# Three tiles per row behind each norm, with the rows' sum of squares after the last tile

### What does this kernel compute?

```python
def rms_norm(x, w):
    xf = x.astype(F32)
    y = xf * lax.rsqrt(jnp.mean(xf * xf, axis=-1, keepdims=True) + EPS)
    return (y * w.astype(F32)).astype(x.dtype)
...
        x = x + rms_norm(m, norm_w[layer, 1])
        f, buf = conv_ffn(rms_norm(x, norm_w[layer, 2]), conv_states[layer], ffn_w_in[layer],
                          ffn_conv_w[layer], ffn_conv_b[layer], ffn_w_out[layer])
        new_conv.append(buf)
        x = x + rms_norm(f, norm_w[layer, 3])
...
def conv_ffn(h, buf, w_in, conv_w, conv_b, w_out):
    L = h.shape[1]
    u = h @ w_in
    ext = jnp.concatenate([buf.astype(u.dtype), u], axis=1)
    c = conv_b
    for j in range(CONV_K):
        c = c + conv_w[j] * ext[:, j:j + L]
    gate, up = jnp.split(c, 2, axis=-1)
    y = (jax.nn.silu(gate) * up) @ w_out
    return y, ext[:, L:]
```

### Which lines change?

For the down projection and both feed-forward networks a new order `gemm_rows` takes the place of `gemm_first`: the first eight rows for tiles 0, 1 and 2 row by row, then for tile 3; rows 8 to 13 of tile 0, then of tile 1; rows 14 and 15 of both; the second halves of tiles 2 and 3; and last the matmul of the sum of squares. Each tile's bank is waited for at its own first product. In the norm, VectorE makes the low parts of the group before ahead of the addition into X instead of behind it, and the weights of chunk 4 are split behind row 11 instead of row 10. The start of the kernel keeps `gemm_first`, with the sum's matmul in its old place.

```diff
--- before.py
+++ after.py
@@ -192,7 +192,7 @@
         STAT = 5
         SUMS = KT.bit_length() - 1
         AHEAD = 3
-        EARLY = [{}, {10: 4, 13: 5}, {10: 4, 13: 5}, {10: 4, 13: 5}]
+        EARLY = [{}, {11: 4, 13: 5}, {11: 4, 13: 5}, {11: 4, 13: 5}]
         assert KT == 2 ** SUMS
         IN = "hgrn_in"
         block = None
@@ -274,8 +274,6 @@
 
             a0, a1 = Chunk(phase, 0, 0), Chunk(phase, 0, 1)
             for ch in (a0, a1):
-                if phase != IN:
-                    pe.wait_ge(evacuated, tile_number(phase, 0, ch.tile) - 3)
                 pe.wait_ge(lo_done, ch.number + 1)
             for kk in range(a0.units):
                 pe.wait_ge(h_ready, KT * s + kk + 1)
@@ -286,8 +284,40 @@
             for k in range(2, 8):
                 gemm_chunk(pe, phase, 0, k, H_HI, H_LO, KT, (h_ready, KT * s) if k == 4 else None)
                 if k == 6:
-                    pe.wait_ge(x_summed, SUMS * (s + 1))
-                    pe.matmul(psum[STAT][:, 0:T], ones[:], ssx[:], start=True, stop=True).then_inc(n_sum, 1)
+                    row_sums(pe, s)
...
+        def row_sums(pe, s):
+            pe.wait_ge(x_summed, SUMS * (s + 1))
+            pe.matmul(psum[STAT][:, 0:T], ones[:], ssx[:], start=True, stop=True).then_inc(n_sum, 1)
...
+        def gemm_rows(pe, phase, s):
...
+            def some(rows, ks):
+                for kk in rows:
+                    pe.wait_ge(h_ready, KT * s + kk + 1)
+                    for k in ks:
+                        ch = Chunk(phase, 0, k)
+                        if kk == 0:
+                            pe.wait_ge(evacuated, tile_number(phase, 0, ch.tile) - 3)
+                        if kk == ch.start:
+                            pe.wait_ge(lo_done, ch.number + 1)
+                        mm = product(pe, psum[ch.tile][:, 0:T], ch, kk - ch.start, H_HI[:, kk, :], H_LO[:, kk, :],
+                                     kk == 0, kk == KT - 1)
+                        if kk == ch.start + ch.units - 1:
+                            mm.then_inc(chunk_done, 1)
+            some(range(0, UNITS), (0, 1, 2))
+            some(range(0, UNITS), (3,))
+            some(range(UNITS, KT - 2), (4,))
+            some(range(UNITS, KT - 2), (5,))
+            some(range(KT - 2, KT), (4, 5))
+            some(range(UNITS, KT), (6,))
+            some(range(UNITS, KT), (7,))
+            row_sums(pe, s)
 
         def gemm_late(pe, phase, part, hi, lo, done, counts):
 
@@ -1093,10 +1123,10 @@
                         dve.wait_ge(y_weighted, KT * (s // 2))
                 dve.tensor_tensor(Y[:, rows, :], Y[:, rows, :], RSA.unsqueeze(1).to_broadcast([P, n, T]), ALU.mult)\
                     .then_inc(y_scaled, n)
+                if pre and g > 0:
+                    lower(g - 1)
                 dve.wait_ge(y_scaled, KT * (s - 1) + k0 + n)
                 dve.tensor_tensor(X[:, rows, :], X[:, rows, :], Y[:, rows, :], ALU.add).then_inc(x_ready, n)
-                if pre and g > 0:
-                    lower(g - 1)
             if pre:
                 lower(len(groups) - 1)
 
@@ -1413,7 +1443,7 @@
                     .then_inc(m["cq_ready"], 1)
 
         def down_pe(pe):
-            gemm_first(pe, "down", 2)
+            gemm_rows(pe, "down", 2)
             for k in range(8, len(CHUNKS["down"])):
                 gemm_chunk(pe, "down", 0, k, H_HI, H_LO, KT)
                 if k == 8:
@@ -1844,7 +1874,7 @@
                     norm_pe(pe, 3)
                 for half in range(2):
                     if half == 0:
-                        gemm_first(pe, f"ffn_in{layer}0", 2 * layer + 1)
+                        gemm_rows(pe, f"ffn_in{layer}0", 2 * layer + 1)
                     run_out_pe(pe, f"ffn_in{layer}{half}", H_HI, H_LO, KT, 8 if half == 0 else 0)
                     run_out_pe(pe, f"ffn_out{layer}{half}", g_hi, g_lo, HF, 0, (g_done, ffn_base(layer, half) * HF))
                 norm_pe(pe, 2 if layer == 0 else 4)
```

### What does the profiler show before the change?

One profiled execution on the slowest core, in us unless ns is written; L12 is line 12 of the kernel. 1 busy time (PEld: TensorE's weight loads), 2 busy tenths in 40 slices (PEclk: granted clock), 3 DMA queues, 4 the chain that ended last, 5 costly groups with the idle time before them and its releaser, 6 DMA issues.

```text
span 2711.6 us, 55304 instructions
## 1 busy us (share of the span) xinstructions
PE 2656.3 (98%) x19742; PEld 2639.2 (97%) x19742; DVE 1759.4 (65%) x2892; ACT 1300.3 (48%) x2173; POOL 410.7 (15%) x792
## 2 busy tenths in 40 slices
PE   8999999999999999999999999999999999999997
PEld 8999999998999999999999999998999999999997
DVE  7787878847766634676645855548766534666644
ACT  6556565545444433444444566535444333444443
POOL 1111111100322100222200000001322101222200
PEclk9999999999999999999999999999999999999999
DMA  6444444443554555545555422344544555445553
GB/s 224 135 147 137 138 140 137 130 146 129 178 168 160 165 165 163 169 160 166 157 170 169 144 90 85 97 164 137 173 164 161 167 163 167 163 162 168 160 167 117
DMA packets 122671, 413.57 MB, mean 153 GB/s; under 512 B 13856, under 2 KB 20160, under 8 KB 122592
## 3 DMA queue, kind: packets, MB, share of 16 engines
q1 hardware_dynamic: 114480, 406.37, 47.1%
q10 hardware_dynamic: 7056, 3.21, 0.4%
q0 software_dynamic: 1056, 2.92, 0.3%
HBM read 406.97 MB, written 5.48 MB: 152 GB/s over the span
## 4 chain that ended last, share of the span: by engine, by line
PE 93%; DVE 5%; ACT 1%; issue 1%; DMA 0%; POOL 0%; SPq 0%; DVEq 0%; ACTq 0%
PE bank L229 30%; PE bank L231 29%; PE bank L230 29%; DVE w_lo L223 1%; DVE X L1097 1%; DVE Y L1094 1%; DVE h_lo L1081 1%; PE bank L793 1%; PE bank L1638 1%; PE bank L752 1%; DVE Y L1111 1%; ACT w_hi L216 0%; PE bank L794 0%; PE bank L759 0%; PE bank L1643 0%
## 5 line engine op out<-in xcount | busy, mean ns | idle before, releaser
L229 PE MATMUL bank<-h_hi,w_hi 128*128 128x288 f32 (+1 forms) x4208 | 1270.2, 302 | 28.2 <-DVE h_lo L1081 12.1
L223 DVE TENSOR_TENSOR w_lo<-raw,w_hi 128x1024 fp32r<-128x1024 f32 (+2 forms) x786 | 955.8, 1226 | 461.2 <-ACT w_hi L216 460.8
L230 PE MATMUL bank<-h_lo,w_hi 128*128 128x288 f32 (+1 forms) x4208 | 1254.4, 298 | 0.0
L231 PE MATMUL bank<-h_hi,w_lo 128*128 128x288 f32 (+1 forms) x4208 | 1250.7, 297 | 0.0
L216 ACT ACTIVATE w_hi<-raw 128x1024 fp32r<-128x1024 f32 (+2 forms) x786 | 807.5, 1037 | 854.2 <-PE bank L231 844.1
L229 PEld LDWEIGHTS bank<-h_hi,w_hi 128*128 128x128 f32 x4208 | 794.2, 189 | 35.1 <-issue 26.7
L231 PEld LDWEIGHTS bank<-h_hi,w_lo 128*128 128x128 f32 x4208 | 797.4, 189 | 0.2
L230 PEld LDWEIGHTS bank<-h_lo,w_hi 128*128 128x128 f32 x4208 | 795.4, 189 | 0.6
L1257 POOL TENSOR_TENSOR ext<-yt,small 128x256 f32<-128x256 f32 x176 | 211.9, 1204 | 1521.0 <-ACT yt L1152 1036.0
L229 PE MATMUL bank<-g_hi,w_hi 128*128 128x288 f32 x1408 | 417.1, 296 | 0.0
L230 PE MATMUL bank<-g_lo,w_hi 128*128 128x288 f32 x1408 | 415.9, 295 | 0.0
(11 more groups left out here) (250 smaller groups left out, 2055.2 us busy)
## 6 DMA issues: line engine op xcount, KB each, us to landing
raw<-in_w_fi SPq DMA_DIRECT2D x352, 512.0 KB, 4.0
raw<-in_w_hi_in SPq DMA_DIRECT2D x128, 512.0 KB, 4.1
raw<-in_w_fo SPq DMA_DIRECT2D x128, 512.0 KB, 3.6
raw<-in_w_fo SPq DMA_DIRECT2D x64, 384.0 KB, 3.4
raw<-in_w_ho SPq DMA_DIRECT2D x32, 512.0 KB, 4.1
raw<-in_w_mo SPq DMA_DIRECT2D x32, 512.0 KB, 4.0
raw<-in_w_down SPq DMA_DIRECT2D x18, 512.0 KB, 4.4
raw<-in_w_ukv SPq DMA_DIRECT2D x16, 512.0 KB, 3.7
```

Source lines behind the costliest of these rows:

```text
L223: dve.tensor_tensor(w_lo[:, ch.slot, 0:n], raw[:, ch.slot, 0:n], w_hi[:, ch.slot, 0:n].bitcast(F32), ALU.subtract).then_inc(lo_done, 1)
L229: pe.matmul(out, w_hi[:, ch.slot, w], rhs_hi, start=start, stop=False)
L230: pe.matmul(out, w_hi[:, ch.slot, w], rhs_lo, start=False, stop=False)
L231: return pe.matmul(out, w_lo[:, ch.slot, w], rhs_hi, start=False, stop=stop)
```

### How long did it take before?

| | us |
|---|---|
| median of 3 runs | 2713.19 (2711.41 to 2713.59) |
| profiled execution, its own time | 2713.47 |
| span of its profile | 2711.6 |
| TensorE busy (matmul) | 2656.3 (98% of the span) |
| VectorE busy | 1759.4 (65%) |
| ScalarE busy | 1300.3 (48%) |
| share of the chain of waits on TensorE | 93% |
| share on VectorE | 5% |

### What happened to the run time?

Slower: a run takes 0.55% more time than it did.

The changed kernel takes 2727.55 us (median of 5 runs, 2725.4 to 2728.05) against 2712.14 us before (2711.14 to 2713.59): a ratio of 1.0055, 95% interval 1.0044 to 1.0066. It is 15.4 us slower, outside the predicted range of 2711.5 to 2725 us.

What follows compares the result with a forecast made beforehand. The prediction took TensorE to bound the kernel where the change acts. A later sum (4.5 us) plus slow clock (3.5) less denser rows (2.5) made 5.5 us more: 2718.7 us, between 2711.5 and 2725 us.

Steps and rivals of the forecast that it cites:

- The sum's place: At three norms: sum of squares moved behind the last 24 products delays its chain and the end, 4.5 us in all.
- how late the sum of squares starts: Sum starts near 1520.3 instead of 1518.64, about 1.6 us later; 1.5 us counted at each of three norms.
- Idle time and a second slow stretch behind the sum: Behind the sum: TensorE idles about 3.5 to 4 us, may fall to low clock again; about 3.5 us slower.
- The gain from denser rows: First rows behind each norm: denser products may end the slow stretch earlier, up to 1.5 us per norm, say 2.5.

### Why the prediction had the direction and missed the size

**The main cause.** The rows' sum of squares starts 3.25, 3.24 and 4.30 us later behind the three norms (34.48, 34.48 and 35.53 us after the matmul that closes the norm's own sum, instead of 31.23), 10.8 us together. The chain behind it starts that much later; meanwhile TensorE stands idle in one stretch of 3.4 to 3.9 us, and in two of the three norms the next 22 and 20 products run at half clock (granted clock 0.50 and 0.51), where 3 and 1 stood 0.24 us apart before: 38 more x 0.107 us, 4.1 us. That is 14.9 us, less 0.4 us by which the chain behind the sum is shorter: 14.5 of the 15.4 us measured; the other 0.9 us stay open. In the third norm the sum is another microsecond late since the clock fell once more ahead of it: behind a 1.65 us wait for weights 14 products stood 0.24 us apart (granted clock 0.50 from 1872 to 1874 us). Two parts of the change make the sum late, each alone: TensorE now does 24 more products ahead of the sum's matmul, and VectorE's new order in the norm, with two splits of weights ahead of an addition, delays the sum of squares itself and the weights. With VectorE's order put back the kernel took 2723.57 us, with the sum's matmul put back 2722.83 us, with both put back 2712.10 us, against 2712.14 us before and 2727.55 us with the change. The sum's matmul waits for both, TensorE's products and VectorE's sum of squares, so the two losses overlap: the place alone costs 11.4 us and VectorE's order alone 10.7 us, and both make 15.4 and not 22.1.

**The sum's place, right in kind.** The prediction said that the sum of squares is the head of a fixed chain, so that moving it behind the last 24 products delays the end and leaves the chain uncovered. The traces show it: from the start of the sum's matmul to the end of the split that TensorE waits for took 14.2 us (first norm) and 4.1 us (second) before, 14.1 and 3.9 after.

**The step that failed: how late the sum of squares starts.** The prediction said that TensorE bounds the kernel here, so that the sum "starts near 1520.3", about 1.6 us later in each norm, 4.5 us over three. That term counted TensorE's products alone: it assumed that neither rows nor weights would keep them waiting, and that VectorE's sum of squares would be ready in time. Measured were 3.2 to 4.3 us, 10.8 over three. VectorE's new order, a part of the change, has no term in the prediction; with the rows' low parts, two splits of weights (VectorE makes the low part of a chunk once ScalarE has made its high part) had moved ahead of the addition into X, which ScalarE waits for. VectorE of the changed kernel, second norm:

```profile
1504.74 0.95 DVE L1111 SCALAR_TENSOR_TENSOR h_lo<-X,norm_w,h_hi 128x288 fp32r<-128x288 f32 x2
1506.69 1.23 DVE L223 TENSOR_TENSOR w_lo<-raw,w_hi 128x1024 fp32r<-128x1024 f32 x1 [1.00 <-ACT w_hi L216]
1507.83 0.75 DVE L1129 TENSOR_TENSOR X<-X,Y 128x576 f32<-128x576 f32 x1
...
1511.14 1.23 DVE L223 TENSOR_TENSOR w_lo<-raw,w_hi 128x1024 fp32r<-128x1024 f32 x1 [1.00 <-ACT w_hi L216]
1512.29 0.75 DVE L1129 TENSOR_TENSOR X<-X,Y 128x576 f32<-128x576 f32 x1
```

and ScalarE at the same time:

```profile
1505.62 1.04 ACT L216 ACTIVATE w_hi<-raw 128x1024 fp32r<-128x1024 f32 x1
1508.62 0.97 ACT L1053 ACTIVATE h_hi<-X,norm_w 128x288 fp32r<-128x288 f32 x2 [1.96 <-DVE X L1129]
1509.49 0.67 ACT L1054 ACTIVATE Y<-X 128x576 f32<-128x576 f32 x1
1510.07 1.04 ACT L216 ACTIVATE w_hi<-raw 128x1024 fp32r<-128x1024 f32 x1
1513.07 0.96 ACT L1053 ACTIVATE h_hi<-X,norm_w 128x288 fp32r<-128x288 f32 x2 [1.96 <-DVE X L1129]
```

VectorE stands 1.00 us for the weights' high part, splits for 1.1 us, and only then adds into X; ScalarE stands 1.96 us for that X, and makes the next weights' high part behind it. The two engines take turns instead of overlapping. In the kernel before, the split of chunk 4 followed a row's low part with no wait, behind X:

```profile
1504.00 0.76 DVE L1097 TENSOR_TENSOR X<-X,Y 128x576 f32<-128x576 f32 x1
1504.68 0.51 DVE L1081 SCALAR_TENSOR_TENSOR h_lo<-X,norm_w,h_hi 128x288 fp32r<-128x288 f32 x1
1505.11 1.22 DVE L223 TENSOR_TENSOR w_lo<-raw,w_hi 128x1024 fp32r<-128x1024 f32 x1
```

The sum of squares thus ended 34.17 us after the closing matmul instead of 31.19, and the weights for the second halves came 1.4 to 1.7 us too late for TensorE, with smaller waits beside. With only these splits moved behind X, the sum of squares ended at 31.25 us; with the sum's matmul put back as well the kernel took 2712.20 us. The rows' low parts ahead of X are therefore harmless, and the splits among them are what VectorE's new order costs. The Trainium skill, "Trainium Architecture — The Big Picture", section "Inside one NeuronCore", says that each engine runs its own stream and meets the others only at semaphores; the two timelines agree: a wait in one stream (1.00 us) held up an addition that had nothing to do with it, and came back as 1.96 us in the other.

**The sum's place alone was also undersized.** With VectorE's order as before, the sum started 2.25 us late, not 1.6: in the second halves TensorE waited 0.47 us for a row and 0.57 us for weights, which a count of products alone leaves out.

**Idle time and a second slow stretch behind the sum, right in kind.** The prediction expected 3.5 to 4 us of idle time there and 3.5 us of slow products over three norms; the traces show 3.4 to 3.9 us, and 4.1 us of slow products, in two of the norms. With the sum's matmul last and VectorE's order back it came in all three, 15 products each.

**The gain from denser rows: won on TensorE, lost on the way to the sum.** The prediction took off 2.5 us for a full clock that comes sooner. It did come sooner: 5.2, 5.9 and 3.0 us from the first row's product in the three norms, 6.4, 6.6 and 6.2 before (the 6.6 us held 23 products, not the 27 that the prediction read from their distance, because of the waits between rows). TensorE started on the second halves of the tiles 1.5 to 2.1 us sooner. But it then waited for the late weights (1.4 to 1.7 us and smaller waits beside), and with these on time it would wait at the sum of squares. In the kernel before, it already did so:

```profile
1518.64 0.75 PE L290 MATMUL bank<-ssx,ones 128*128 128x288 f32 x2 [0.32 <-DVE ssx L1111]
```

With the row order alone it waited 0.79 us there, and the time stayed (2712.10 us). VectorE's sum of squares, not TensorE, set the moment from which the chain runs; the trace before showed it. The terms together: 5.5 us were predicted; the late sum adds 6.3 us, the gain that did not reach the end 2.5 us, the slow products behind the sum 0.6 us, and the shorter chain takes off 0.4 us, which gives the 14.5 us above.

### What carries over to other kernels?

When an engine already waits at a step for another engine's result, a denser order ahead of that step only makes it wait longer there (0.32 us became 0.79 us with TensorE's row order alone, at the same time of the kernel); move the step that heads the longest chain forward, never behind work that used to cover it. Before an operation is moved up in one engine's stream, look at every wait it carries with it: a split that waits for a second engine, put ahead of what that second engine waits for, makes the two take turns. Two changes that delay the same step need not add their costs (11.4 and 10.7 us made 15.4 here), so each has to be undone alone, and both together, to be seen.

### What did the runs show of the hardware that was not expected?

The clock after an idle stretch is no function of the stretch's length alone. In the changed kernel 3.40 us of idle time behind the sum left TensorE at full clock (granted clock 1.00), and 3.43 us left 22 products at half clock. A much shorter wait can do it too: with the sum's matmul put back, TensorE waited 1.65 us for weights in each of the three norms; in the first, 14 of the products behind it stood 0.24 us apart, in the other two none did (a wait of 0.59 us lay ahead of it in the first norm, one of 0.38 us in the others). Waits of 2.79 and 2.76 us for the sum in that kernel were followed by 14 slow products each, one of 1.69 us by none. Where the clock fell behind such waits and behind the sum, the slow stretch held 14 to 22 products. The Trainium skill, "TensorE: Matmul & The Clock Gate", section "What's actually happening", says that the number of slow products at a start varies from run to run of one kernel; no run here shows that; what the traces show is that it varies between the norms of one execution (2, 22 and 20 behind the sum in the changed kernel).
